# Up pass: later weights requested behind every second product, down weights, gate weights and quad 0's products requested in parts

**Profile.** The page is one execution under the profiler, slowest core; times in us unless marked ns, Lnnn a source line. Parts: engine busy times, 40 slices in busy tenths (PEclk is TensorE's granted clock), DMA queues, the critical chain, the costliest instruction groups (busy, mean ns, idle before and its releaser), DMA issues.

```text
span 1065.3 us, 19610 instructions; the slowest of 8 cores (1055.2 to 1065.3 us)
## 1 busy us (share of the span) xinstructions
PE 1038.0 (97%) x5638; PEld 499.3 (47%) x5638; DVE 676.1 (63%) x1114; ACT 533.4 (50%) x1077; POOL 454.5 (43%) x637
## 2 busy tenths in 40 slices
PE   8899999999999999999999999999999999999995
PEld 3344554544444445544444445555444444444442
DVE  5678668974456555537778888899887433333334
ACT  4768779754223242224666666777665122222223
POOL 2526536764256433333443436655444233333333
PEclk9999999999999999999999999999999999999998
DMA  9950384668987478549981314921583566657331
GB/s 176 205 159 33 101 204 127 141 131 160 255 297 228 154 193 237 155 89 220 221 156 40 70 40 100 176 74 41 140 198 102 134 171 166 158 141 173 104 84 61
DMA packets 79064, 154.89 MB, mean 145 GB/s; under 512 B 40048, under 2 KB 46448, under 8 KB 75248
## 3 DMA queue, kind: packets, MB, share of 16 engines
q1 hardware_dynamic: 69168, 115.56, 36.5%
q0 software_dynamic: 9648, 37.82, 22.0%
q10 hardware_dynamic: 144, 0.26, 0.1%
HBM read 129.59 MB, written 51.10 MB: 170 GB/s over the span
## 4 chain that ended last, share of the span: by engine, by line
PE 84%; DMA 6%; DVE 2%; ACT 2%; POOL 2%; issue 2%; SPq 0%; DVEq 0%; POOLq 0%; ACTq 0%
PE bank L758 29%; PE bank L792 14%; PE bank L623 11%; PE bank L654 6%; PE bank L637 6%; PE bank L804 5%; DMA arena<-xpT 3%; PE bank L472 3%; DMA arena<-w_in 3%; PE bank L460 2%; PE bank L769 2%; PE bank L816 1%; PE bank L448 1%; PE bank L839 1%; PE bank L683 0%
## 5 line engine op out<-in xcount | busy, mean ns | idle before, releaser
L758 PE MATMUL bank<-arena 128*128 128x512 bf16 x1408 | 312.9, 384 | 0.0
L1668 DVE SCALAR_TENSOR_TENSOR arena<-bank,arena 128x511 f32<-128x511 f32 (+1 forms) x352 | 242.8, 743 | 33.6 <-ACT arena L1166 31.2
L758 PEld LDWEIGHTS bank<-arena 128*128 128x128 bf16 x1408 | 138.1, 99 | 164.7 <-issue 15.8
L2084 POOL TENSOR_TENSOR arena<-arena 128x512 bf16<-128x512 f32 x88 | 112.0, 1273 | 175.2 <-ACT arena L1171 162.1
L792 PE MATMUL bank<-arena 128*128 128x512 bf16 x704 | 154.4, 379 | 0.0
L1166 ACT ACTIVATE arena<-bank,arena 128x512 f32<-128x512 f32 x176 | 134.9, 774 | 0.1
L623 PE MATMUL bank<-arena 128*128 128x512 bf16 (+1 forms) x640 | 130.8, 347 | 0.0
L792 PEld LDWEIGHTS bank<-arena 128*128 128x128 bf16 x704 | 68.9, 98 | 83.1
L1078 ACT ACTIVATE arena<-bank 128x512 f32<-128x512 f32 (+1 forms) x80 | 41.7, 530 | 102.2 <-PE bank L623 102.2
L623 PEld LDWEIGHTS bank<-arena 128*128 128x128 bf16 x640 | 57.7, 98 | 61.1 <-issue 0.9
L1963 POOL TENSOR_TENSOR arena<-arena 128x512 bf16<-128x512 f32 (+1 forms) x40 | 46.4, 1161 | 92.7 <-DVE arena L1563 87.2
(11 more groups left out here) (249 smaller groups left out, 1419.3 us busy)
## 6 DMA issues: line engine op xcount, KB each, us to landing
arena<-w_up POOLq DMA_DIRECT2D x22, 512.0 KB, 11.6
d_g<-arena SPq DMA_DIRECT2D x20, 512.0 KB, 2.8
arena<-d_g SPq DMA_DIRECT2D x20, 512.0 KB, 7.3
arena<-w_in POOLq DMA_DIRECT2D x8, 1024.0 KB, 22.4
arena<-xp SPq DMA_DIRECT2D x16, 512.0 KB, 7.4
d_h<-arena SPq DMA_DIRECT2D x16, 512.0 KB, 5.4
arena<-d_h SPq DMA_DIRECT2D x16, 512.0 KB, 7.0
y_p<-arena SPq DMA_DIRECT2D x14, 512.0 KB, 3.1
```

Source lines behind the costliest of these rows:

```text
L758: m = e.matmul(p[:, :], wup[j][:, k, col(a)], x2v[q][:, k, :], start=k == 0, stop=k == 7)
L1668: s = e.scalar_tensor_tensor(out=ya[:, n:512], in0=B.of("up", q, j, a)[:, 0:512 - n], scalar=cwc(k, c), in1=ya[:, n:512], op0=ALU.mult, op ...
L2084: e.tensor_tensor(out=g[:, col(j % 4, 512)], in0=y[:, 0:512], in1=y[:, 512:1024], op=ALU.mult).then_inc(*up("o3", "g", q, j))
```

**Timings so far.**

| what | value |
|---|---|
| time, median of 3 runs | 1061.63 us (1061.27 to 1062.31) |
| profiled execution, its own time | 1066.83 us |
| its span, slowest core (7) | 1065.3 us |
| span and mean granted TensorE clock, core 0 | 1055.2 us, 0.996 |
| the same, core 4 | 1064.9 us, 0.987 |
| the same, core 7 | 1065.3 us, 0.987 |
| PE busy, core 7 | 1038.0 us (97%) |
| up pass, core 7, in the chain of waits | 489.47 to 818.56 us, no wait of PE listed |
| its first 720 matmuls (45 products) | 158.17 us |

**Task.**

```python
def conv_ffn(xn, w_up, conv_w, conv_b, w_down, conv_state):
    h = xn @ w_up                                     # up pass: (T, 1024) @ (1024, 2*2816)
    hp = jnp.concatenate([conv_state, h], axis=1)
    y = conv_b + sum(hp[:, j:j + T] * conv_w[j] for j in range(3))
    a, b = jnp.split(y, 2, axis=-1)
    return (gelu(a) * b) @ w_down                     # down pass: (T, 2816) @ (2816, 1024)

h = h + conv_ffn(rmsnorm(h, norm_ffn_w), ...)
h = h + sigmoid(rmsnorm(h, norm_ple_w) @ w_ple_gate) * (p @ w_ple_proj)
y = rmsnorm(h, final_norm_w)
```

**Change tried.** The later up weights (slice 8 and slices 10 to 21) are requested before every second product instead of every product. The six parts of the down weights are requested behind slices 0, 3, 6, 9, 12, 15 of quad 2 instead of 0 to 5. The gate weights go out as four requests behind slices 10, 13, 16, 19 of quad 3 instead of one behind slice 10, and the small embedding weight behind slice 20. The six reloads of quad 0's g are requested at slices 10, 12, ..., 20 of quad 3 instead of all at slice 10; SyncE's stream has the stores of g at slices 11, 15 and 19 between them. VectorE scales the gate weights after each part's own wait. No arithmetic changes.

```diff
         def scale_wp():
-            e.wait_ge(*on("wpg", 0))
             for k in range(8):
+                if k % 2 == 0:
+                    e.wait_ge(*on("wpg%d" % (k // 2), 0))
                 e.tensor_scalar(out=vPg[:, k, :], in0=vPg[:, k, :], scalar1=nwc(2)[:, k:k + 1], scalar2=None,
                                 op0=ALU.mult).then_inc(*up("v4", "wpg", k))
...
+        WPG = (NH, NH + 3, NH + 6, NH + 9)
+
+        def w_pg_load(b):
+
+            e.dma_start(out=vPg[:, 2 * b:2 * b + 2, :], in_=w_pg[:, 2 * b:2 * b + 2, :]).then_inc(*dma("wpg%d" % b, 0))
+
         e.wait_ge(*on("p2", "wb", 3, 7))
         for n, (q, j) in enumerate(UPO):
-            if n < len(WUP2):
-                w_up_load(WUP2[n])
+            if n % 2 == 0 and n // 2 < len(WUP2):
+                w_up_load(WUP2[n // 2])
...
-                if j < 6:
-                    if j == 0:
-                        for i in range(4):
-                            e.wait_ge(*on("st_h%d" % QH.slot((3, i)), 3, i))
-                            e.wait_ge(*on("st_x2_%d" % QXB.slot((3, i)), 3, i))
-                    w_dn_load(j)
+                if j == 0:
+                    for i in range(4):
+                        e.wait_ge(*on("st_h%d" % QH.slot((3, i)), 3, i))
+                        e.wait_ge(*on("st_x2_%d" % QXB.slot((3, i)), 3, i))
+                if j % 3 == 0 and j < 18:
+                    w_dn_load(j // 3)
             if (q, j) == (3, 0):
                 ys_prod(NJ - 1)
-            if (q, j) == (3, NH):
-                e.wait_ge(*on("p3", "up", 3, NH - 1, 1))
-                e.dma_start(out=vPg, in_=w_pg).then_inc(*dma("wpg", 0))
+            if q == 3 and j in WPG:
+                if j == WPG[0]:
+                    e.wait_ge(*on("p3", "up", 3, NH - 1, 1))
+                w_pg_load(WPG.index(j))
+            if (q, j) == (3, NJ - 2):
                 e.wait_ge(*on("o3", "cs"))
                 e.dma_start(out=tPp, in_=r2(w_pp)).then_inc(*dma("wpp", 0))
...
         for q, j in UPO:            # SyncE
             if j % 4 == 3 or j == NJ - 1:
                 g_store(q, j)
...
-            if (q, j) == (3, NH):
-                e.wait_ge(*on("p3", "up", 3, NH - 1, 1))
-                for b in range(6):
-                    g_load(0, b)
+            if q == 3 and j >= NH and j % 2 == 0:
+                if j == NH:
+                    e.wait_ge(*on("p3", "up", 3, NH - 1, 1))
+                g_load(0, (j - NH) // 2)
```

**Predicted.** The prediction took TensorE to bound the up pass, its only loss there being clock dips. It summed 1061.6 - 4 (fewer dips) + 3 (wait for the last reload) to 1060.6 us, range 1057.0 to 1064.5.

**Effect.** New time over old: 1.0061, so slower.

| what | before | changed |
|---|---|---|
| median | 1061.45 us | 1068.02 us |
| lowest and highest | 1061.05 to 1062.31 us | 1065.11 to 1069.88 us |
| runs | 6 | 6 |

The ratio is 1.0061, with a 95% interval of 1.0043 to 1.0078: slower by 6.6 us, and outside the range of the prediction. The profiled execution of the changed kernel took 1065.11 us, the fastest of its six; that of the kernel before took 1066.83 us, 5.4 us above the median of this table. So the two traces can't be subtracted whole; they are read stage by stage. Of the executions timed beside the experiments some had one die at a lower clock for part or all of their time (5 of the 46 of the kernel before, up to 1236.64 us): the ratios and intervals leave them out, the medians given do not.

What follows compares the result with a forecast made beforehand.

Steps and rivals of the forecast that it cites:

- Clock dips worth 4 us off the time: Up pass, core 7: six dips to about 0.90, 1 us each; spread requests remove about four, 4 us off slow cores.
- A wait of 3 us for the last reload: Down pass after 20 matmuls: TensorE wants it at 822.9, it lands at 825.3; 2.4 us, 3 with shared queues, every core.
- What delays the reload: Quad 0's last reload stands behind SyncE's store of slices 16 to 19, issued at 818.05, so goes out at 818.4.
- the store and a gate part sharing the queues: At the last reload: store and gate part on the queues lengthen TensorE's wait from 2.4 to 3 us.
- The base of 6.9 us: Last reload of quad 0's product: 6.9 us to landing, from going out at 818.4 to 825.3.
- No wait for the up weights, and the gate weights in time: Last up weight: 10 us against median 11.6, no or very short wait; last gate part lands before VectorE's scaling reaches it.
- The sum: Whole kernel: 1061.6 us, minus 4 for clock dips, plus 3 for the last reload's wait, gives 1060.6 us.

**Why the prediction was wrong.**

The main cause of the outcome: the last reload of quad 0's product reached the first tile of the down pass too late. It was requested 0.4 us behind a 512 KB store on the same queue while the last quarter of the gate weights came in from GpSimd's queue, took 6.1 to 8.8 us to landing, and TensorE wanted it some 4.4 us after the request. TensorE waited 1.9 to 4.6 us, and on six of eight cores then ran some 3.4 us at half clock. With that one reload requested two slices earlier the kernel took 1061.87 us, 0.9999 of the kernel before, and with all reloads as before 1061.41 us (0.9996); with the last gate part requested 7 us earlier, or the reload exchanged with the store, 1061.69 and 1061.56 us. The change as it stands took 1068.02 us, 1.0061 of the kernel before.

Point by point:

- **Clock dips worth 4 us off the time: the step that failed most.** The prediction counted six stretches of 10 us with a granted clock near 0.90 in the trace of before, and took 4 us for them from the timed median of 1061.6 us. But with only the weights spread the time was 0.9996 of before, 0.9986 to 1.0006, so at most 1.5 us came of it. What the prediction had wrong is that the median held these dips. They stood in one execution: its cores 4 to 7 had a mean granted clock of 0.987 to 0.990, and it took 1066.83 us, 5.2 us above the median from which the gain was taken. In 41 other executions of the same kernel every core had 0.989 or more, but for two cores of the one that took 1066.94 us. Nor did the heavy requests bring dips by themselves: in the trace of the kernel with the weight requests as before and only the reloads spread, the DMA share is near 1 in the same places, and the clock is at 1.00 through the up pass on all eight cores. The term was about zero, not 4 us.
- **A wait of 3 us for the last reload: right in place, too small in size for the slowest core.** The prediction put the wait before the 21st matmul of the down pass, on every core, and it was there: 1.9 to 4.6 us, 2.9 on average. But the slowest core sets the time, and in the trace that was the core with 4.6 us.
- **The half clock behind the wait was left out.** TensorE stood still for 2.2 us or more on six cores, and the granted clock then fell to 0.50, which cost core 0 another 1.7 us; with the same wait filled by 20 useless matmuls the clock stayed at 1.00 on all cores. The Trainium skill, "TensorE: Matmul & The Clock Gate", section "What's actually happening", states that an idle TensorE falls to 1.2 GHz and comes back only after a stretch of sustained work. The trace agrees, with 0.50 from 819 to 822.5 us on core 0, though the two cores with the shortest waits (1.9 and 2.0 us) kept 1.00.
- **What delays the reload: half named.** The prediction blamed the store in front and added 0.6 us for "the store and a gate part sharing the queues". Neither makes it late alone: behind the store with the gate part requested 7 us earlier the reload took 3.2 to 4.7 us, ahead of the store with the gate part beside it 2.9 to 5.4 us, with both 6.1 to 8.8 us. The base of 6.9 us was the median of four reloads of this size with other company, three of them later in the down pass: too high for the transfer alone, and on five of eight cores too low for the company it had.
- **No wait for the up weights, and the gate weights in time: right.** The weights landed in 6.9 instead of 11.6 us in the median, and no core lists a wait for either.
- **The sum.** Forecast 1061.6 - 4 + 3. Measured, with the trace's own terms for core 0: 1061.5 + 0 + 4.6 + 1.7 = 1067.8 us, beside a median of 1068.0 us. The traced execution itself was shorter, 1065.1 us, so this sum is a fit of sizes and no proof, and that it comes so near is luck. Over all cores and not the slowest alone, the mean span was 1061.4 us in the six executions of the changed kernel and 1057.8 us with the reloads put back, 3.6 us less; the trace has 2.9 us of wait on average and, by estimate, 1.3 us of half clock (1.7 us on six of eight cores). The proof is that taking away the wait takes away the loss.

How store and gate part delay the reload together is read from landing times alone, as the order of packets wasn't looked at. The Trainium skill, "DMA: Bandwidth & Descriptors", section "Queues, rings and completion order", states that each DMA engine consumes the descriptors of one ring in order and alternates between queues packet by packet. The runs agree in part. The request that stood second on SyncE's queue took the delay: the reload 6.1 to 8.8 us behind the store, and the store 7.1 to 11.5 us behind the reload when the two were exchanged. But the first one hardly felt the gate part: with it beside, the store took 3.0 to 3.5 us on seven cores (6.8 us on one), against 2.9 us without it on most cores. An even turn between the queues would have slowed both, so why the second request pays nearly alone stays open.

Not known: whether the longer of the changed kernel's runs (up to 1069.88 us) had a longer wait or more cores at half clock.

**What to carry to other kernels.**

Where loads are spread until just before their use, give each one its own deadline: time of the consumer's wait, minus the landing time with everything that is requested in the same microsecond, on its own queue and on others. Here one request out of the spread missed by 2 to 5 us, and moving any of three things (the reload by two slices, the gate part by two slices, or the reload ahead of the store) mended it all. A short idle time of TensorE can cost more than its length (here on six of eight cores, 1.7 us on top), so hide it or fill it with work that is due anyway; with work that isn't due, nothing was won here. And a gain that is read from one profiled execution must not be taken off a timed median that lies 5 us below it; the mean granted clock of each core, which every timed execution lists, shows whether the median holds the loss at all.

**What the runs showed of the hardware that was not expected.**

- A granted clock between the two levels. In the kernel before, core 7, windows at the edges and in the middle of one dip:

```profile
791.00:792.00 1.00, 1.00 (x6) 0.41 (x5) 0.96 (x2) 0.63 (x3) 0.41 (x1) 0.95 0.99 180
794.00:795.00 1.00, 1.00 (x6) 0.39 (x4) 0.23 (x2) 1.00 (x3) 0.00 (x0) 0.81 1.33 201
797.00:798.00 1.00, 1.00 (x6) 0.49 (x5) 0.86 (x2) 0.06 (x1) 0.00 (x0) 1.00 1.09 193
```

  It stands at 0.81 for some 5.3 us, under a TensorE that never idles; in the up pass only cores 4 to 7 show it. The Trainium skill, "TensorE: Matmul & The Clock Gate", section "Seeing it yourself", tells of a limiter of peak current that takes a whole die to 13/16 (0.81) under dense matmuls of several cores and holds it while the load lasts. The level and the die agree with the trace; the duration doesn't: eight cores with dense matmuls ran at 1.00 for most of the pass. In the up pass the dips lay in stretches with busy DMA engines, but the trace with only the reloads spread has the same traffic and no dip there, so what trips them is open.
- A dip of that kind costs 1 us (5.3 us at 0.81). A wait of 2.2 to 4.6 us cost 1.7 us on top by the 0.50 at its end. Cores 1 and 5, idle for 1.9 and 2.0 us, kept 1.00; core 3, idle for 2.2 us, did not.
- A reload of 256 KB behind a store of 512 KB landed in 3.3 us on most cores; one more transfer of 512 KB from another queue took it to as much as 8.8 us, 2.7 times as long. It then landed together with that transfer: on each core the two times to landing, from requests 0.5 us apart, differ by 0.4 us or less.
